# First gathered tile's maxima ahead of the head, context rows within the group norm, and products with u three steps ahead of those with v

## The edit

Four edits go together. The maxima of tile 1 (`first_stage(1, ...)`) move from steps 0 to 4 of the loop to a place ahead of the head's one-hots; the routing of tile 1 moves from steps 4 to 8 to steps 0 to 4, and the loop's rows begin at step 4 rather than 8, 412 rather than 400 of the 512 being due by step 95. `hidden` runs three steps ahead of `back` rather than two. Some context rows move into the last unit of the scan, the first filters and the group norm of the latent tiles, 8 leave the place ahead of the scoring, and 12 more rows use the narrow ring of four slots ahead of the wide one of eight. The GELU of the context's dots moves ahead of the group norm's square root.

```diff
+LEAD = 3
-WIDE_FROM, WIDE_TO = 126, 238
+NARROW_FROM, WIDE_FROM, WIDE_TO = 126, 138, 238
...
-        k = n % (CR + EXTRA) if n < WIDE_FROM else (n - WIDE_FROM) % slots if n < WIDE_TO else (n - WIDE_TO) % CR
+        k = n % (CR + EXTRA) if n < NARROW_FROM else (n - NARROW_FROM) % CR if n < WIDE_FROM else (n - WIDE_FROM) % slots if n < WIDE_TO else (n - WIDE_TO) % CR
...
-EARLY = 400
+EARLY = 412
 def rows_by(i):
-    return max(0, min(EARLY, (i - 8) * EARLY // 87)) + max(0, min(ROWS - EARLY, (i - 95) * (ROWS - EARLY) // 31))
+    return max(0, min(EARLY, (i - 4) * EARLY // 91)) + max(0, min(ROWS - EARLY, (i - 95) * (ROWS - EARLY) // 31))
 def groups_by(i):
     if i < QI:
-        return GROUPS + min(GROUPS, max(0, (i - 6) * 4 // 3))
+        return GROUPS + min(GROUPS, max(0, (i - 3) * 8 // 7))
...
-FIRST_STEPS = {1: (0, 4), 2: (24, 32)}
-FIRST_DONE = {1: 4, 2: 4 + 8}
+FIRST_STEPS = {2: (24, 32)}
+FIRST_DONE = {1: 8, 2: 8 + 8}
-ROUTE_STEPS = {1: (4, 8), 2: (40, 54)}
+ROUTE_STEPS = {1: (0, 4), 2: (40, 54)}
 UNIT_ROWS = {**{l: 2 if l in (0, 1, 7, 10) else 1 for l in range(13)}, 13: 3, 15: 1}
-ROWS_THEN = 8
+LAST_ROWS = {**{l: 2 if l < 8 else 1 for l in range(13)}, 15: 1}
+ROWS_THEN = 0
...
+            hidden(2)
             pe.wait_ge(S("slT_ok"), 2)
             for g in range(GROUPS):
                 gate_group(g)
-            for i in range(2, ETILES):
+            for i in range(LEAD, ETILES):
                 hidden(i)
-                back(i - 2)
-                while ng < groups_by(i - 2):
+                back(i - LEAD)
+                while ng < groups_by(i - LEAD):
                     gate_group(ng)
                     ng += 1
...
+                        act.wait_ge(S("c_used"), SLOTS)
+                        A(dots_c, dots_c, ACT.Gelu).then_inc(S("gelu_ok"), 1)
                         act.wait_ge(S("sq_mean"), 6)
...
                 own.do(V.tensor_scalar(var, mu, 1.0 / HD, GN_EPS, ALU.mult, ALU.add), S("sq_mean"))
+                if lo:
+                    rows_c(4)
                 dve.wait_ge(S("root_ok"), (4 if lo == 0 else 6))
...
                     own.do(V.tensor_tensor(Y[:, t, :], Y[:, t, :], ps[:, t % 2, :], ALU.mult), S("gm_ok"))
+                    if t == 2:
+                        rows_c(3)
+                if lo:
+                    rows_c(1)
...
                 filter_tile(0, 2 * (nf % 2), win[:, j, :], yf_0[:, 0, j, :], yf_0[:, 1, j, :], hbias_0 if j == 0 else None)
                 nf += 1
+                rows_c(1 if j < 2 else 0)
...
                 gate_tile(t, t - 1)
+            for r in range(0, 2 * EXPH, 2):
+                first_stage(1, r, r + 2)
             dve.wait_ge(S("h2_ok"), 2 * (GT - 1))
...
-                if n == WIDE_FROM:
+                if n == WIDE_FROM + CR:
                     pool.wait_ge(S("gm_ok"), NT)
```

More of the change, by code:

```diff
@@ L480, in _ @@
             sp.wait_ge(S("unit_ok"), len(UNITS))
-            sp.wait_ge(S("c_used"), WIDE_FROM - 1)
+            sp.wait_ge(S("c_used"), NARROW_FROM - 1)
             sp.dma_start(g2, a["rwkv_g2"][0]).then_inc(S("ld_g2"), 16)
@@ L533, in _ @@
                 load_v(i)
-            for i in range(ETILES):
+            for i in range(ETILES + LEAD):
                 if i + UB < ETILES:
@@ L537, in _ @@
                     load_u(i + UB)
-                if i >= 2 and i - 2 + VB < ETILES:
-                    sp.wait_ge(S("v_mm"), i - 1)
-                    load_v(i - 2 + VB)
+                if i >= LEAD and i - LEAD + VB < ETILES:
+                    sp.wait_ge(S("v_mm"), i - LEAD + 1)
+                    load_v(i - LEAD + VB)
                 if i == 100:
@@ L1201, in _ @@
             ng = GROUPS
-            for i in range(2, ETILES):
+            for i in range(LEAD, ETILES):
                 hidden(i)
-                back(i - 2)
-                while ng < groups_by(i - 2):
+                back(i - LEAD)
+                while ng < groups_by(i - LEAD):
                     gate_group(ng)
                     ng += 1
-            back(ETILES - 2)
-            back(ETILES - 1)
+            for i in range(ETILES - LEAD, ETILES):
+                back(i)
         @block.scalar
@@ L1465, in _ @@
                     mix_out()
-                    act.wait_ge(S("c_used"), SLOTS)
-                    A(dots_c, dots_c, ACT.Gelu).then_inc(S("gelu_ok"), 1)
             act.wait_ge(S("hy_ok"), 2 + 2 * NLT)
@@ L1560, in _ @@
                 A(gates[:, d, :], ps[:, 6 + d, 2 * P:3 * P], ACT.Copy).then_inc(S("slT_ok"), 1)
+            gelu_out(2)
             for g in range(GROUPS):
                 gates_out(g)
-            ng, ne, nr = 2, GROUPS, 4
+            ng, ne, nr = LEAD, GROUPS, 4
             for i in range(ETILES):
-                while ng < min(i + 3, ETILES):
+                while ng < min(i + LEAD + 1, ETILES):
                     gelu_out(ng)
-                    while ne < groups_by(ng - 2):
+                    while ne < groups_by(ng - LEAD):
                         gates_out(ne)
@@ L1833, in begin, with rows_c @@
                 mask(n, 1)
+            def rows_c(k):
+                for _ in range(k):
+                    next(crow, None)
             def group_norm(lo, hi):
@@ L2045, in context_rows @@
                         dve.wait_ge(S("c_used"), c - 1)
-                    slot, dst = (gring_u if c < WIDE_FROM else gring_c)[k], acc_c[c % 2]
+                    slot, dst = (gring_u if c < NARROW_FROM else gring_c)[k], acc_c[c % 2]
                     if e == 0:
@@ L2069, in aside @@
                 if n >= 4:
-                    for _ in range(UNIT_ROWS.get(l, 0)):
+                    for _ in range((LAST_ROWS if n == len(UNITS) - 1 else UNIT_ROWS).get(l, 0)):
                         next(crow, None)
@@ L2127, in _ @@
                     route_sub(ts_c, tsum_c, "top_sub")
-            def rows_c(k):
-                for _ in range(k):
-                    next(crow, None)
             own.settle()
@@ L2333, in gate_tile, with first_stage @@
                     route_gate(ts, tsum, wall[:, t - 1, :])
+            def first_stage(t, r0, r1):
+                dve.wait_ge(S("sc_ok"), 4 * EXPH + r1)
+                stage1([(sc_b[t - 1][:, r, :], sv[:, t - 1, r, :], si[:, t - 1, r, :]) for r in range(r0, r1)], "s1_ok")
             for t in (3, 4):
@@ L2345, in _ @@
             rown.settle()
-            def first_stage(t, r0, r1):
-                dve.wait_ge(S("sc_ok"), 6 * EXPH)
-                stage1([(sc_b[t - 1][:, r, :], sv[:, t - 1, r, :], si[:, t - 1, r, :]) for r in range(r0, r1)], "s1_ok")
             for d in range(2):
@@ L2416, in _ @@
                     pool.wait_ge(S("c_used"), prev + 1)
-                if n == WIDE_FROM:
+                if n == WIDE_FROM + CR:
                     pool.wait_ge(S("gm_ok"), NT)
-                pool.indirect_dma_start((gring_u if n < WIDE_FROM else gring_c)[k], None, a[("peer_u", "peer_v")[e]][0],
+                pool.indirect_dma_start((gring_u if n < NARROW_FROM else gring_c)[k], None, a[("peer_u", "peer_v")[e]][0],
                                         bass.IndirectOffsetOnAxis(ap=ids_c[:, m:m + 1], axis=0)).then_inc(c_here[k], 16)
```

## What the kernel has to compute

```python
def peer(h, p, l):
    q = (x @ p['peer_wq'][l]).reshape(T, PEER_HEADS, 2, PEER_HALF)
    s = jnp.einsum('thpd,phkd->thpk', q, p['peer_keys'][l])
    sv, si = lax.top_k(s, PEER_TOPK)                       # 16 maxima of 128, per head and half
    cand = sv[:, :, 0, :, None] + sv[:, :, 1, None, :]
    cidx = si[:, :, 0, :, None] * N_KEYS + si[:, :, 1, None, :]
    top_s, pos = lax.top_k(cand.reshape(T, PEER_HEADS, 256), PEER_TOPK)
    eidx = jnp.take_along_axis(cidx.reshape(T, PEER_HEADS, 256), pos, axis=-1)
    gate = jax.nn.softmax(top_s, axis=-1)
    ...
    act = jax.nn.gelu(jnp.einsum('cd,ced->ce', xc, u_tab[ic]), approximate=False) * gc
    return jnp.einsum('ce,ced->cd', act, v_tab[ic])
```

## Baseline

| what | before |
|---|---|
| median of 3 runs | 2431.44 us (2430.06 to 2436.95) |
| the profiled execution's own time | 2435.27 us |
| its span in the profile | 2433.1 us |
| PE busy | 2232.2 us (92%) |
| DVE busy | 1750.5 us (72%) |
| POOL busy | 962.1 us (40%) |
| ACT busy | 472.1 us (19%) |
| DMA | 647.03 MB, 266 GB/s over the span |
| mean granted TensorE clock | 0.948 |

### Profiler output for the unedited kernel

How to read it: one execution, slowest core, us unless ns; L and a number is a source line. 1 busy time by engine, 2 the same in 40 slices (tenths; PEclk the granted TensorE clock), 3 DMA queues, 4 the chain that set the end, 5 groups by cost and what they waited for, 6 DMA issues and landing times.

```text
span 2433.1 us, 44100 instructions
## 1 busy us (share of the span) xinstructions
PE 2232.2 (92%) x18266; PEld 1556.0 (64%) x18266; DVE 1750.5 (72%) x3451; ACT 472.1 (19%) x1014; POOL 962.1 (40%) x775
## 2 busy tenths in 40 slices
PE   6999979687788779999999999999999999998996
PEld 3555547476677644445888777767767677775664
DVE  2121264266799965998898878898999888876767
ACT  3111224235344312012222010100001000000101
POOL 0000000001456632656300067667656676764652
PEclk9999989789889979999996899999999999999999
DMA  8341120411677745989830399999999999999997
GB/s 332 139 173 69 66 90 3 173 45 34 210 247 239 271 165 198 346 336 351 328 132 19 106 342 383 362 348 409 407 361 396 409 408 407 395 408 411 409 409 302
DMA packets 163936, 647.03 MB, mean 266 GB/s; under 512 B 21062, under 2 KB 21958, under 8 KB 158298
## 3 DMA queue, kind: packets, MB, share of 16 engines
q0 software_dynamic: 110592, 402.70, 43.7%
q1 hardware_dynamic: 53146, 241.52, 25.9%
HBM read 635.50 MB, written 8.65 MB: 265 GB/s over the span
## 4 chain that ended last, share of the span: by engine, by line
PE 60%; DMA 13%; DVE 13%; issue 6%; POOL 4%; ACT 3%; SPq 0%; DVEq 0%; POOLq 0%; ACTq 0%
DMA arena<-in_peer_v,arena 10%; PE ps L1162 10%; PE ps L1173 9%; PE ps L620 7%; PE ps L1184 6%; PE ps L1138 5%; POOL arena L2419 3%; PE ps L1111 2%; PE ps L1083 2%; DVE arena L2253 2%; PE ps L624 2%; POOL arena L2431 2%; PE ps L1072 2%; DMA arena<-in_peer_u,arena 2%; PE ps L813 1%
## 5 line engine op out<-in xcount | busy, mean ns | idle before, releaser
L1173 PE MATMUL ps<-arena 128*128 128x512 f32 x1024 | 464.9, 597 | 26.4 <-DVE arena L2292 26.3
L1162 PE MATMUL ps<-arena 128*128 128x256 f32 x2048 | 478.4, 388 | 0.0
L2431 POOL DMA_INDIRECT arena<-in_peer_u,arena x256 | 340.0, 1328 | 334.7 <-DVE arena L2015 180.1
L1162 PEld LDWEIGHTS ps<-arena 128*128 128x128 f32 x2048 | 391.5, 194 | 70.7 <-issue 21.5
L2431 POOL DMA_INDIRECT arena<-in_peer_v,arena x256 | 299.8, 1171 | 203.8 <-DVE arena L2253 147.5
L2253 DVE SCALAR_TENSOR_TENSOR arena<-arena 128x1024 f32<-128x1024 f32 x252 | 316.1, 1283 | 85.1 <-DMA arena<-in_peer_v,arena 83.6
L2419 POOL DMA_INDIRECT arena<-in_peer_u,arena x128 | 167.5, 1309 | 485.2 <-DVE arena L2015 312.6
L1173 PEld LDWEIGHTS ps<-arena 128*128 128x128 f32 x1024 | 194.3, 191 | 225.3 <-issue 218.4
L2248 DVE SCALAR_TENSOR_TENSOR arena<-arena 128x1024 bf16<-128x1024 f32 x256 | 302.2, 1221 | 26.9 <-DMA arena<-in_peer_u,arena 26.2
L1184 PEld LDWEIGHTS ps<-arena 128*128 128x128 bf16 x3072 | 206.4, 156 | 49.0 <-issue 45.1
L1184 PE MATMUL ps<-arena 128*128 128x32 bf16 x3072 | 209.4, 243 | 4.6 <-DVE arena L2285 4.0
(11 more groups left out here) (373 smaller groups left out, 3017.5 us busy)
## 6 DMA issues: line engine op xcount, KB each, us to landing
arena<-in_uT SPq DMA_DIRECT2D x128, 512.0 KB, 6.8
arena<-in_peer_v SPq DMA_DIRECT2D x128, 512.0 KB, 6.8
arena<-in_w_ada SPq DMA_DIRECT2D x12, 2048.0 KB, 13.0
arena<-in_peer_wq SPq DMA_DIRECT2D x12, 2048.0 KB, 9.2
arena<-in_w_in SPq DMA_DIRECT2D x6, 2048.0 KB, 8.3
arena<-in_w_out SPq DMA_DIRECT2D x4, 2048.0 KB, 9.2
arena<-in_peer_u,arena POOLq DMA_INDIRECT x384, 8.5
arena<-in_peer_v,arena POOLq DMA_INDIRECT x384, 11.4
```

Source lines behind the costliest of these rows:

```text
L1162: m = pe.matmul(ps[:, 4 + i % 2, 0:ND], us[i % UB][:, k, :], hTd[:, k, :], start=(k == 0), stop=(k == KD - 1))
L1173: m = pe.matmul(ps[:, 2 * r + c, :], sgel[:, i % SBUFS, P * r:P * r + P], vs[i % VB][:, 512 * c:512 * c + 512], start=(i == 0), stop=(i == ...
L2431: pool.indirect_dma_start(gring[:, n % RING, :], None, a[("peer_u", "peer_v")[e]][0], bass.IndirectOffsetOnAxis(ap=ids[:, t, m:m + 1], axi ...
```

## Timing with the edit

Run time went up by 0.57%.

| what | before | after |
|---|---|---|
| median | 2435.07 us (8 runs, 2430.06 to 2442.13) | 2450.36 us (8 runs, 2444.78 to 2453.81) |
| ratio after to before | | 1.0057, 95% interval 1.0042 to 1.0072 |
| the profiled execution's own time | 2435.27 us | 2444.78 us |
| its span in the profile | 2433.1 us | 2443.0 us |

The change makes the kernel some 14 us slower (0.0057 of 2435 us). The prediction was 2420 us.

A forecast was written before the change was run, and what follows sets the result against it. VectorE was taken to bound the head, PE then DMA the expert loop, and routing the first gather. Gains of 5 to 18 us, with perhaps 2 given back, were taken as 11: 2420 us, range 2405 to 2434.

The forecast's parts named there:

- may give back 2 us: Context stage: its 24 rows there still wait for DMA, so it may lose 2 us of the gain.
- Into idle time (3.8 us at the square root alone): Group norm: eleven context rows at 1.27 us move from the scoring stage into idle time there.
- The freed 14 us: VectorE ahead of the head: moved context rows free 14 us against 23 us of maxima; head starts about 9 us later.
- The head's own sum: Head to first gather: routing four steps earlier, 6.8 us each; first gather near 1404 + 9 - 27 = 1386 us.
- Twelve rows leave the last 31 steps: 15 us: End of the expert loop, where DMA limits: twelve rows of 0.52 MB fewer, 15 us at 411 GB/s.
- should hide part of PE's short waits: Expert loop: the lead of three steps hides part of PE's short waits for VectorE; no separate size given.
- The rival that I named: Head: freed 14 us miss VectorE's path, head slips 23 us, DMA total ends later, at 2441 us; slower given 0.11.

## Afterwards

### Why the prediction was wrong

The forecast was 2420 us, faster by 11 us, and the kernel came out at 2450.36 us, slower by 0.57% (interval 0.42 to 0.72%). The main cause of the loss is the context rows within and around the group norm, which delay the Hyena stage and with it the scoring and the first gather of the loop. With that part undone and the rest of the change kept the kernel takes 2435.21 us, 0.9999 of the kernel before; with that part alone it takes 2457.61 us, 1.0078. The forecast gain is not there either: without the context part, too, the kernel is no faster than before (interval 0.9983 to 1.0015).

**The context stage "may give back 2 us": this is the step that failed.** From the group norm to the scoring the kernel takes 14.4 us more (248.8 to 263.2). I had taken VectorE's idle time there as free, and it was not. There are two costs in this stretch:

- Three rows stand between the gate products of the norm's second and third tile. TensorE waits for the later ones 3.40 us rather than 0.78, its granted clock falls to 0.50 behind that wait, and the second set of Hyena filter products takes 14.02 us where it took two times 3.70 with 0.38 between. By the end of the filters 10.6 of the 14.4 us are lost. The Trainium skill, "TensorE: Matmul & The Clock Gate", section "Why this matters for your kernels", advises against idle gaps between bursts of matmuls, behind which the clock falls to its lower level. By that rule the trace agrees: 0.50 behind the wait of 3.40 us, 1.00 behind that of 0.78. Without these rows (and one behind them) the wait, the clock and the filters are as before, and the ratio falls from 1.0057 to 1.0034, though the two intervals overlap. That is less than 10.6 us, since the second cost, told next, then stands bare: TensorE waits 7.78 us a step later, and its clock falls to 0.50 there.
- Rows in that stretch go through a ring of four slots, and the wide ring of eight begins with those same four. So no gather leaves for 16.30 us, and VectorE waits 9.94 us for the fifth of the 24 context rows that it works off behind the filters; these rows take 44.3 us rather than 40.6, the rest of the 14.4. I had named that these rows wait for DMA, and not that the change itself stops their gathers. With the wide ring's four new slots used first, on top of the removal of the rows at the gate products, the stretch from the norm to the scoring is 249.1 us and the kernel is at 0.9999 of the time before.

A smaller cost lies ahead of the norm: the last unit of the scan, in which context rows were moved as well, takes 44.4 to 46.5 us in the six kernels with this edit and 40.5 to 42.6 in the three without. I had no term for it, and what in it costs the time stays open.

**"Into idle time (3.8 us at the square root alone)."** The wait was not filled. It is now spent on the GELU (4.31 us), since ScalarE does this ahead of the root, and the four rows come behind it: the reciprocal is 3.35 us later (920.14 against 916.79), though the norm itself began 1.2 us earlier. That delay does no harm by itself: with the four rows kept and only the rows behind the gate products gone, TensorE's wait is the 0.78 us of before, and its transposes begin 34.0 us behind the norm's start, against 33.9.

**"The freed 14 us": VectorE was freed and gained nothing.** It was done with the context rows 7.0 us earlier (1233.0 against 1240.0), though the scoring began 13.2 us later. But the maxima of the dense tiles go at the pace of the scores, so its routing began at 1242.9 us (1241.3 before), and then it waited 7.25 us for an exponential that stands behind the scoring's own work in ScalarE's order. With the 23.0 us of maxima the head opened 32.9 us later, where I had 9. Of these, 13.2 us are the late scoring; counted from the scoring it is 19.7 us, and 22.4 without the context part, so the freed rows brought 2.7 us of the 14.

**The head's own sum was right where it stands by itself.** From the head's opening to the first gather the kernel takes 83.5 us rather than 112.1, so 28.6 us less; I had 27 for the four steps. The lead of three has a small part in it: with the lead alone the stretch is 109.8 us. Together with the head's 19.7 us the first gather comes 8.9 us closer to the scoring, where I had 14 to 18.

**"Twelve rows leave the last 31 steps: 15 us."** This gain did not come. Both kernels move the same 647.03 MB, and moving rows from late to early steps did not shorten a stretch over which DMA is full. From the first gather to the end all nine kernels (the two and seven that keep or undo parts of the change) take 1029 to 1037 us, although their loops begin (first product with v) at anything from 1351.8 to 1394.2 us; the DMA share over that stretch is 1.01 before (1404 to 2411 us, 393 GB/s) and 1.00 after (1408 to 2420 us, 394 GB/s). With the maxima back in the loop its products began 17.6 us earlier and the first gather left 5.9 us later; the two traced executions end 5.7 us apart (spans of 2443.0 and 2448.7 us), and the medians agree (2450.36 and 2450.44 us). So in the traces the end follows the first gather, not the loop's start, from which it is 1053 to 1080 us. It follows the scoring nearly as closely (1275.6 to 1285.5 us), and no run tells the two apart.

**The lead "should hide part of PE's short waits".** Alone it does not: 24.3 us of waits for VectorE rather than 26.3, and a ratio of 1.0005. It brings the first gather 3.8 us closer to the scoring (251.9 to 248.1), and the stretch behind it is 6.0 us longer. In the whole change the waits for VectorE do fall, to 9.3 us in the expert products with v, with 6.0 us for blocks of v from DMA, and nothing is won by it. From the first gather to the end the seven kernels with the lead of three take 1032.7 to 1037.0 us, the two without it 1029.1 and 1030.4. Why this gain is lost behind the first gather was not tried.

**The rival that I named** (the freed time does not reach VectorE's path, the head slips by 23 us, slower) happened as far as the head goes, but it is not why the kernel is slower: with the maxima ahead of the head and the lead, but without the context rows' part, the kernel is neither faster nor slower.

### What to carry to other kernels

Idle time of an engine is free only if what is put there ends before the engine's next result is wanted: ask which engine waits for that result, and what its clock does behind a longer wait. When rows are used earlier, look at which slot the next gather needs, and let a ring that grows begin with its new slots. Where DMA is full to the end, count what moves its first transfer; moving work about behind it won nothing here.

### What the runs showed of the hardware

A wait of 3.40 us ahead of some small transposes was enough for the granted clock to fall from 1.00 to 0.50, and it stayed there through products that kept PE busy 13.63 of 14 us (944 to 958 us). The same products ran at 1.00 behind a wait of 0.78 us. The first set of filters, which ran at 0.50 in both kernels, took the same 14.02 us in both. Two kernels with other placements show such a fall at a later place: around waits of 7.78 and 11.01 us the clock stood at 0.50, while behind one of 2.16 us in the changed kernel it stayed at 1.00. So a placement that made TensorE wait 2.6 us longer cost its next stage more than twice that: from the transposes' start to the end of the second filters 18.0 us (939.67 to 957.63) rather than 11.0 (937.25 to 948.21).
